# Expert weights: the down weights of two steps fetched together, with longer rows

### Which function is being tuned?

```python
def moe_ffn(x, w_router, router_bias, w_gate, w_up, w_down):
    ...  # each token picks one group of 4 experts, and 2 experts in it; gates (N, 16)
    h = jax.nn.silu(jnp.einsum('nd,edf->enf', xt, w_gate)) * jnp.einsum('nd,edf->enf', xt, w_up)
    h = h * gates.T.astype(h.dtype)[:, :, None]
    y = jnp.einsum('enf,efd->nd', h, w_down)
    return y.reshape(B, S, D)
```

### Which lines change?

The two down staging buffers become one buffer of 1 MB and two of 512 KB. One call fetches the down weights of two steps: 512 columns in each row in place of 256. It is made at every second step, after the low parts of both steps that the buffers hold are made. The 1 MB buffer lies where `tmp` and `rotated` are, so its first fetch waits for their last readers, and `h_slot` and `silu_slot` move elsewhere. The high and low parts of the second half of a step's down weights are now made by two instructions each, one for each piece.

```diff
-        dn_stage = [sb("down_stage0", [P, M_SLOT])]
+        dn_stage1 = [sb("down_stage1", [P, 2, 512])]
...
-        dn_stage = dn_stage + [over(at_stage, "down_stage1", [P, M_SLOT], at=8192)]
+        dn_stage0 = over(at_tmp, "down_stage0", [P, 4, 512])
+        dn_stage1 = dn_stage1 + [over(at_stage, "down_stage2", [P, 2, 512], at=8192)]
...
-            return dn_stage[u - 4][:, :].rearrange("p (c n) -> p c n", c=4)
+            return dn_stage0[:, :, 256 * (st % 2):256 * (st % 2) + 256]
+
+        def staged_half(i, st):
+            return dn_stage1[i][:, :, 256 * (st % 2):256 * (st % 2) + 256]
...
-                def down_weights(st, i):
+                def down_weights(st):
+                    at = slice(256 * (st % 4), 256 * (st % 4) + 512)
+                    block = group_of(st // 4) * 8 + l * 32
                     if st > 0:
-                        sp.wait_ge((dn_lo, dn_lo_pool)[i], l * STEPS + st)
-                    src = a["w_dn"][bass.ds(group_of(st // 4) * 8 + (l * 32 + 4 * i), 4), :, 256 * (st % 4):256 * (st % 4) + 256]
-                    sp.dma_start(staged(4 + i), src.rearrange("c p n -> p c n")).then_inc(dn_landed[i], 16)
+                        sp.wait_ge(dn_lo, l * STEPS + st)
+                    else:
+                        sp.wait_ge(xs_hi_done, 8 * (2 * l + 1) + KD)
+                    sp.dma_start(dn_stage0[:, :, :], a["w_dn"][bass.ds(block, 4), :, at].rearrange("c p n -> p c n")).then_inc(dn_landed[0], 16)
+                    if st > 0:
+                        sp.wait_ge(dn_lo_pool, l * STEPS + st)
+                    for h in range(2):
+                        sp.dma_start(dn_stage1[h][:, :, :], a["w_dn"][bass.ds(block + 4 + 2 * h, 2), :, at].rearrange("c p n -> p c n"))\
+                            .then_inc(dn_landed[1], 16)
...
                 for st in range(STEPS):
                     for i in range(2):
                         if st + 2 < STEPS:
                             gate_up_weights(st + 2, i)
-                    for i in range(2):
-                        if st + 1 < STEPS:
-                            down_weights(st + 1, i)
+                    if st % 2 and st + 1 < STEPS:
+                        down_weights(st + 1)
...
-                    nc.gpsimd.tensor_tensor(m_lo[5][:, :], dn_stage[1][:, :], m_hi[5][:, :].bitcast(F32), ALU.subtract).then_inc(dn_lo_pool, 1)
+                    nc.gpsimd.tensor_tensor(parts(m_lo[5])[:, 0:2, :], staged_half(0, st), parts(m_hi[5])[:, 0:2, :].bitcast(F32), ALU.subtract)
+                    nc.gpsimd.tensor_tensor(parts(m_lo[5])[:, 2:4, :], staged_half(1, st), parts(m_hi[5])[:, 2:4, :].bitcast(F32), ALU.subtract)
+                    pool.drain().then_inc(dn_lo_pool, 1)
...
-                    act.wait_ge(gu_landed[u // 2] if u < 4 else dn_landed[u - 4], 16 * (st0 + st + 1))
+                    if u < 4:
+                        act.wait_ge(gu_landed[u // 2], 16 * (st0 + st + 1))
+                    else:
+                        act.wait_ge(dn_landed[u - 4], 16 * (u - 3) * ((st0 + st) // 2 + 1))
...
-                    copy(parts(m_hi[u]), staged(u)).then_inc(gu_hi if u < 4 else dn_hi, 1)
+                    if u == 5:
+                        copy(parts(m_hi[5])[:, 0:2, :], staged_half(0, st))
+                        copy(parts(m_hi[5])[:, 2:4, :], staged_half(1, st)).then_inc(dn_hi, 1)
+                    else:
+                        copy(parts(m_hi[u]), staged(u, st)).then_inc(gu_hi if u < 4 else dn_hi, 1)
```

More of the change, by code:

```diff
@@ L159, in build_program, with staged @@
         gu_stage = [over(at_stage, "gate_up_stage0", [P, 4, 512])] + gu_stage
-        dn_stage = dn_stage + [over(at_stage, "down_stage1", [P, M_SLOT], at=8192)]
-        def staged(u):
+        dn_stage0 = over(at_tmp, "down_stage0", [P, 4, 512])
+        dn_stage1 = dn_stage1 + [over(at_stage, "down_stage2", [P, 2, 512], at=8192)]
+        def staged(u, st=0):
             if u < 4:
                 return gu_stage[u // 2][:, :, 256 * (u % 2):256 * (u % 2) + 256]
-            return dn_stage[u - 4][:, :].rearrange("p (c n) -> p c n", c=4)
+            return dn_stage0[:, :, 256 * (st % 2):256 * (st % 2) + 256]
+        def staged_half(i, st):
+            return dn_stage1[i][:, :, 256 * (st % 2):256 * (st % 2) + 256]
         def gate_or_up(st, i):
@@ L182, in build_program @@
         slot_row = over(at_rstd, "slot_row", [P, T])
-        h_slot, sg_slot = over(at_tmp, "h_slot", [P, 2, 256]), over(at_rot, "silu_slot", [P, 2, 256])
+        h_slot, sg_slot = over(at_sums, "h_slot", [P, 2, 256], at=4096), over(at_sums, "silu_slot", [P, 2, 256], at=6144)
         cursor[0] = region2
@@ L404, in gate_up_weights @@
                     sp.dma_start(gu_stage[i][:, :, :], src.rearrange("c p n -> p c n")).then_inc(gu_landed[i], 16)
-                def down_weights(st, i):
+                def down_weights(st):
+                    at = slice(256 * (st % 4), 256 * (st % 4) + 512)
+                    block = group_of(st // 4) * 8 + l * 32
                     if st > 0:
-                        sp.wait_ge((dn_lo, dn_lo_pool)[i], l * STEPS + st)
-                    src = a["w_dn"][bass.ds(group_of(st // 4) * 8 + (l * 32 + 4 * i), 4), :, 256 * (st % 4):256 * (st % 4) + 256]
-                    sp.dma_start(staged(4 + i), src.rearrange("c p n -> p c n")).then_inc(dn_landed[i], 16)
+                        sp.wait_ge(dn_lo, l * STEPS + st)
[7 more added lines that the diff above has]
+                            .then_inc(dn_landed[1], 16)
                 for i in range(2):
                     gate_up_weights(0, i)
-                for i in range(2):
-                    down_weights(0, i)
+                down_weights(0)
                 for i in range(2):
@@ L1893, in lo @@
                         v.wait_ge(dn_hi, 2 * (st0 + st) + 1)
-                    tt(parts(m_lo[u]), staged(u), parts(m_hi[u]).bitcast(F32), ALU.subtract)\
+                    tt(parts(m_lo[u]), staged(u, st), parts(m_hi[u]).bitcast(F32), ALU.subtract)\
                         .then_inc(gu_lo if u < 4 else dn_lo, 1)
```

### Where does the old version spend its time?

One profiled execution on the slowest core, in us unless ns is written; L12 is line 12 of the kernel. 1 busy time (PEld: TensorE's weight loads), 2 busy tenths in 40 slices (PEclk: granted clock), 3 DMA queues, 4 the chain that ended last, 5 costly groups with the idle time before them and its releaser, 6 DMA issues.

```text
span 3554.8 us, 42222 instructions
## 1 busy us (share of the span) xinstructions
PE 3316.1 (93%) x14900; PEld 2595.3 (73%) x14900; DVE 1946.6 (55%) x3040; ACT 1391.6 (39%) x2064; POOL 396.8 (11%) x241
## 2 busy tenths in 40 slices
PE   7899889998988989999988999999998999989998
PEld 5667677765666776788866788877886767768886
DVE  4764687467646864544465644465354443465343
ACT  4453477444535764322223222232223544432121
POOL 2101122321011223000010000010001000010000
PEclk9999999999999999999999999999999999999999
DMA  3101499521015995232312232324232212013232
GB/s 116 52 1 60 165 322 321 171 62 46 1 60 197 322 307 168 68 101 88 101 50 88 66 100 89 101 73 143 91 103 104 89 36 71 24 60 103 92 99 73
DMA packets 174980, 389.60 MB, mean 110 GB/s; under 512 B 11312, under 2 KB 70064, under 8 KB 174192
## 3 DMA queue, kind: packets, MB, share of 16 engines
q1 hardware_dynamic: 173424, 377.45, 32.8%
q0 software_dynamic: 1408, 10.23, 0.8%
HBM read 381.34 MB, written 6.29 MB: 109 GB/s over the span
## 4 chain that ended last, share of the span: by engine, by line
PE 67%; DVE 14%; DMA 8%; ACT 5%; DVEq 3%; issue 2%; POOL 1%; POOLq 0%; ACTq 0%; SPq 0%
PE ps L549 18%; PE ps L551 18%; PE ps L550 18%; DMA gate_up_stage<-in_w_gu 8%; DVE moe_lo L1894 4%; PE ps L685 3%; ACT moe_hi L1100 2%; PE ps L707 2%; PE ps L652 1%; PE ps L691 1%; PE ps L788 1%; PE ps L755 1%; ACT w_hi L1100 1%; PE ps L643 1%; DVE w_lo L1524 1%
## 5 line engine op out<-in xcount | busy, mean ns | idle before, releaser
L1524 DVE TENSOR_TENSOR w_lo<-w_stage,w_hi 128x1024 fp32r<-128x1024 f32 (+3 forms) x310 | 398.4, 1287 | 846.5 <-ACT w_hi L1100 845.8
L549 PE MATMUL ps<-xs_hi,w_hi 128*128 128x512 f32 (+2 forms) x1952 | 776.5, 398 | 57.6 <-DVE w_lo L1524 19.3
L1100 ACT ACTIVATE w_hi<-w_stage 128x1024 fp32r<-128x1024 f32 (+3 forms) x350 | 382.0, 1093 | 1026.9 <-PE ps L551 1013.3
L551 PE MATMUL ps<-xs_hi,w_lo 128*128 128x512 f32 (+2 forms) x1952 | 770.5, 395 | 0.0
L550 PE MATMUL ps<-xs_lo,w_hi 128*128 128x512 f32 (+2 forms) x1952 | 769.9, 394 | 0.0
L549 PEld LDWEIGHTS ps<-xs_hi,w_hi 128*128 128x128 f32 (+2 forms) x1952 | 368.1, 189 | 158.7 <-issue 37.4
L551 PEld LDWEIGHTS ps<-xs_hi,w_lo 128*128 128x128 f32 (+2 forms) x1952 | 367.9, 188 | 85.2
L550 PEld LDWEIGHTS ps<-xs_lo,w_hi 128*128 128x128 f32 (+2 forms) x1952 | 368.9, 189 | 82.7
L1894 DVE TENSOR_TENSOR moe_lo<-gate_up_stage,moe_hi 128x1024 fp32r<-128x1024 f32 x224 | 269.4, 1244 | 122.5 <-ACT moe_hi L1100 122.3
L1100 ACT ACTIVATE moe_hi<-gate_up_stage 128x1024 fp32r<-128x1024 f32 x224 | 226.1, 1054 | 151.5 <-DMA gate_up_stage<-in_w_gu 148.0
L551 PE MATMUL ps<-h_hi,w_lo 128*128 128x512 f32 x704 | 278.1, 395 | 0.0
(11 more groups left out here) (368 smaller groups left out, 4993.4 us busy)
## 6 DMA issues: line engine op xcount, KB each, us to landing
gate_up_stage<-in_w_gu SPq DMA_DIRECT2D x112, 1024.0 KB, 5.8
w_stage<-in_f_gu SPq DMA_DIRECT2D x174, 512.0 KB, 3.5
down_stage<-in_w_dn SPq DMA_DIRECT2D x112, 512.0 KB, 5.9
w_stage<-in_f_dn SPq DMA_DIRECT2D x64, 704.0 KB, 4.1
w_stage<-in_w_in SPq DMA_DIRECT2D x30, 512.0 KB, 3.6
w_stage<-in_d_qk SPq DMA_DIRECT2D x24, 512.0 KB, 3.6
w_stage<-in_w_out SPq DMA_DIRECT2D x16, 512.0 KB, 3.6
w_stage<-in_d_v SPq DMA_DIRECT2D x12, 512.0 KB, 3.5
```

What stands on the lines that cost most here:

```text
L549: pe.matmul(o, lh, rh, start=start, stop=False)
L551: return pe.matmul(o, ll, rh, start=False, stop=stop)
L1100: copy = lambda o, i: nc.scalar.activation(o, i, ACT.Copy)
L1524: tt(w_lo[:, s, 0:n], stage[:, s, 0:n], w_hi[:, s, 0:n].bitcast(F32), ALU.subtract).then_inc(w_split, 1)
```

### How fast was the old version?

| what | value |
| --- | --- |
| time, median of 3 runs | 3557.75 us (3553.91 to 3563.88) |
| the profiled execution: its own time, its span | 3556.55 us, 3554.8 us |
| PE busy, of the span | 3316.1 us, 93% |
| DVE, ACT, POOL busy | 55%, 39%, 11% |
| chain that ended last, DMA `gate_up_stage` | 8% of the span |
| from 520 to 560 us (experts of the first layer): busy PE, DVE, ACT, POOL | 36.97, 27.94, 28.06, 11.39 of 40 us |
| the same stretch: DMA share, rate | 0.95, 321 GB/s |
| from 440 to 640 us: `gate_up_stage` transfers issued; moved | 41; 64.40 MB, 322 GB/s |
| from 440 to 720 us: PE waiting for `h_slot` of DVE | 19.3 us in 18 waits |

### Did it help?

Slower: a run takes 0.60% more time than it did.

| what | value |
| --- | --- |
| time, median of 4 runs | 3580.01 us (3579.63 to 3583.44) |
| beside it, the kernel before | 3556.81 us (3553.91 to 3563.88), 4 runs |
| ratio | 1.0060, 95% interval 1.0043 to 1.0077: slower by 23 us |
| the profiled execution: its own time, its span | 3579.94 us, 3578.2 us |

The page of the kernel after: span, the SP queue's line (packets, MB, share of 16 engines), the chain that ended last by engine, and the issues (KB each, median us to landing).

The account below looks back on a forecast made before the run. Weight transfers were taken to bound the expert stages. Pairs of 21.15 us instead of 19.5, over 28 pairs, cost 46 us, giving 3604 us, between 3535 and 3645; faster 0.22, within 0.3% 0.11, slower 0.67.

Parts of the forecast that it names:

- The transfers set the pace where the change acts: Expert stages of the two layers: DMA engines busy 0.95 of the time, 20.5 steps of 9.76 us in 200 us.
- Longer rows bring little: Weight transfers: 1 MB took 3.09 us in 2 KB rows (gate/up), 2.87 us in 1 KB rows (down).
- The short step is held by the gate/up buffer's own round, 8.75 us, and the long one takes 12.4: Expert-stage pair: short step 3.65 + 5.1 = 8.75 us, queue running dry; long step 4 x 3.1 = 12.4 us.
- The 1.9 us of fixed time: Gate/up buffer's landing: 3.2 us per MB and 1.9 us fixed, so 1 MB by itself takes 5.1 us.
- 21.15 instead of 19.5, and 28 pairs cost 46 us: Expert stages: a pair of steps takes 21.15 us instead of 19.5; over 28 pairs the kernel loses 46 us.
- The extra small instructions lie off the path: Down weights' second half: the extra small instructions of ScalarE and GpSimd lie off the path; no cost was counted.
- The rival named in the prediction: Expert steps: short rows prevent 9.05 us; without dry queue, 56 steps gain 0.7 us each, 3518 us; faster given 0.22.

### Why was the prediction right in direction and twice too large?

The kernel was forecast to get 46 us slower, 3604 us; it got 23 us slower, 3580.01 us (ratio 1.0060, 95% interval 1.0043 to 1.0077), inside the range of 3535 to 3645.

The main cause is that the down weights of both halves are fetched in the same step. That step has 4 MB in the queue and the next 2 MB. In the short step the queue runs empty (0 GB/s over two slices of 0.75 us), and the DMA engines' share in the expert stage falls from 0.95 to 0.85. With only the fetch of the second half of the down weights moved one step later, so that every step asks for 3 MB, the kernel took 0.9982 of the time before (0.9969 to 0.9996) in place of 1.0060: 0.78% of 3557 us, some 28 us, which is more than the measured loss. (Every second of those later fetches took neighbouring columns, of the same number and length.)

Point by point:

- "The transfers set the pace where the change acts" held. Before, the DMA engines were busy 0.94 to 0.95 of 200 us of each expert stage; after, 0.84 to 0.85, and the stages took longer for the same bytes. They grew by less than the engines' idle time: from the first step to the last, the two stages went from 262.25 and 270.52 us at shares of 0.94 and 0.92 to 281.44 and 277.07 at 0.82 and 0.83, which is 26 us more of time and an estimated 60 us more of idle engines. The rest was made up by moving more while busy.
- "Longer rows bring little" held. With rows of 2 KB and buffers, sizes and order of the fetches as before (other weights in some places, as many bytes), the ratio was 0.9988 (0.9971 to 1.0004). With the uneven fetch and rows of 1 KB it was 1.0091 (1.0059 to 1.0123). The Trainium skill, in the section "Rules for kernel authors" of the page "DMA: Bandwidth & Descriptors", gives 1 MiB or more for each DMA as the way to the most bandwidth. Here one half of the down weights went from transfers of 512 KB to transfers of 1 MiB, and the mean rate in the stage fell from 322 to 302 GB/s; how evenly they were asked for counted for more.
- "The short step is held by the gate/up buffer's own round, 8.75 us, and the long one takes 12.4" held: between landings of that buffer one pair of steps in the trace has 8.77 and 12.20 us, and the mean of both layers is 8.7 and 12.3. The round of the short steps is as it was put together: mostly 3.5 to 3.7 us from a landing to the next request (3.65 forecast), and 4.9 to 5.4 us from there to the next landing, 5.1 in the median (5.1 forecast). When each buffer was asked for again in two halves, which shortens this round (and halves the rows of those weights), the ratio came down from 1.0060 to 1.0018 (1.0002 to 1.0033), and a pair to 20.1 us. The forecast for the pair of steps was 21.15 us; the two layers had 21.15 and 20.71. The 1.9 us of fixed time in that round were worked out from two rows of other stages: 512 KB landed in 3.5 us and 704 KB in 4.1. The Trainium skill, in the section "Anatomy of one DMA — SWDGE (gpsimd) path" of the page "DMA: Bandwidth & Descriptors", states about 2.0 us fixed for transfers issued from GpSimd; the rows here, issued from SyncE, agree.
- The step that failed is the subtraction: "21.15 instead of 19.5, and 28 pairs cost 46 us". The 19.5, the time of a pair before, came from counting 41 gate/up transfers in 200 us of the first layer alone, where one transfer more or less is some 0.5 us a pair. Timed by a ScalarE copy that every step has, the pairs before were 19.59 us in the first layer and 20.26 in the second, 19.93 in the mean. The pairs after were 20.93, so a pair cost 1.00 us and not 1.65. Over the 24 pairs that were measured this is 24 us, in place of 28 times 1.65; what is left of the two layers cost 1.8 us more, and the other stages took 2.4 us less. Of the 0.65 us a pair that the forecast had too much, the baseline has 0.43 and the pair after 0.22. Each trace is one execution: with long rows put in alone the pairs were 20.05 us in the first layer and 19.58 in the second, so the second layer is not slower as such.
- "The extra small instructions lie off the path" is not borne out. They were put at nothing. Put alone into the kernel before, they made it 13.5 us slower (ratio 1.0038, 1.0025 to 1.0051). That they add as much inside the changed schedule is not shown: with four pieces in place of two the ratio was 1.0089 (1.0054 to 1.0124), beside 1.0060. The evenly fetched kernel has them as well and is a little faster than before, so the terms don't add up as a plain sum. Where they cost, no trace shows.
- The rival named in the prediction, that short rows keep the mean step from its quickest 9.05 us, is excluded by the run with long rows alone: it asked for 40 us of gain, and the interval ends at 0.29%, some 10 us.

### What carries over to other kernels?

Where a single queue is busy 95% of the time, ask what is in it at each moment, not only how many bytes and how long the rows: joining two steps' fetches into one leaves the total alone and makes one step too full and the next too empty, unless the buffers let the surplus be fetched early. A doubled buffer that is asked for only when all of it has been used is no prefetch; two such buffers whose fetches alternate keep the load even at no further cost in memory. And a baseline for a difference should be measured over every stage that the difference is multiplied by, and much more finely than the difference.

### What did the runs show of the hardware that was not expected?

- Row length shows in the engines' rate by no more than a few per cent. GB/s over share, from 440 to 640 us: 339 before (322 over 0.95) and 345 with long rows put in alone (314 over 0.91); 344 with the uneven fetch and short rows (299 over 0.87) and 355 with it and long rows (302 over 0.85); 330 where gate and up have the short rows and the down weights the long ones (310 over 0.94). The uneven fetch itself raises the figure as well (339 to 344 with short rows). At the end of the run the long rows alone show no gain clear of noise (0.9988, 0.9971 to 1.0004).
- While its queue is full, the kernel after moves 380 to 415 GB/s in most slices of 0.75 us, so the mean of 322 GB/s before, at a share of 0.95, is no ceiling of the engines.
- The share of the queue in the page fell from 32.8% of 3554.8 us to 31.9% of 3578.2 us for the same bytes. It looks like a gain of the long rows, but the kernel with the uneven fetch and short rows has the same 31.9% (of 3584.3 us): the share of the whole run holds other stages too and is too coarse for the few per cent in this one.
- GpSimd's subtraction takes 1.30 us for 128x512 and 2.99 us for 128x1024 in the median: two halves are no longer than the whole, and GpSimd's busy time is 396.8 us before and 399.9 with the small instructions alone, so their 13.5 us is not GpSimd's busy time.
